# A transformer step on one core: sums of the second FFN's weights in column slices, SwiGLU values by token halves

## What was changed

The sums of the weight quarters are made in 11 column slices of 256 columns (0.5 MB, rows of 1 KB), 44 copies and 44 additions. GpSimd issues them one by one between the low parts, from the first unit of the first FFN to the last but one of the input projection: one step after each unit, two after every third. A round has eight steps; its additions use slices that earlier rounds made, and at its first step GpSimd waits for all that is under way. SyncE waits for 44 additions before the first load of a sum. In the second FFN the products gs and nu give h2 by token halves, and each half is split on its own (two high and two low parts for each group); the reciprocal of the norm is also taken by halves. The high and low parts of the ring's first two tiles come earlier within the output projection. Renamed semaphores and shifted counts that follow from this are left out below.

```diff
--- before.py
+++ after.py
@@ -127,6 +127,7 @@
 EMPTIED = ("S2", "g2", "S3", "S1", "u2", "S4")
 FIRST_EMPTIED = ("S2", "S3", "S1", "g2", "u2", "S4")
 RING6 = 6
+SLICES = DFC // 2
 AHEAD = 4


...
@@ -697,7 +698,7 @@
                     lo6_wait(sp, n - RING6)
                 sp.dma_start(raw6(n, k), src).then_inc(ring_loaded[n % RING6], 16)

-            sp.wait_ge(sums_added, 16 * 4)
+            sp.wait_ge(sums_added, 16 * 4 * SLICES)
             first_chunk = 0
             for ph in range(3):
                 for gr in range(F2_GROUPS[ph]):
...
@@ -791,33 +792,45 @@
             pool.wait_ge(xsq_step, 7 * (QT + 1))
             pool.memset(bump[:, 1:2], 0.0).then_inc(xss_ready, 1)

-            def add_to(k, src):
-                pool.dma_start(sums[k], src, accum_op=ALU.add, max_dma_last_dim=8192).then_inc(sums_added, 16)
-
-            for k, src in enumerate((up2[0:DCV], gate2[0:DCV], gate2[0:DCV], gate2[DCV:D])):
-                pool.dma_start(sums[k], src).then_inc(sums_copied, 16)
-            u0 = U_F1
-            for part_, iters in enumerate((KA // 2, KB // 2)):
-                with pool.Fori(0, iters) as i:
-                    for j in range(4):
-                        lo(u0 + j, i, 4)
-                u0 += 4 * iters
-                if part_ == 0:
-                    pool.wait_ge(sums_copied, 16 * 4)
-                    add_to(0, up2[DCV:D])
-                    add_to(2, up2[0:DCV])
-                else:
-                    pool.wait_ge(sums_added, 16 * 3)
-                    add_to(3, sums[1])
-                with pool.Fori(0, 2) as i:
-                    for j in range(4):
-                        lo(u0 + j, i, 4)
-                u0 += 8
-                if part_ == 0:
-                    pool.wait_ge(sums_added, 16 * 2)
-                    add_to(1, sums[0])
-            for u in range(U_M1, U_M3 - 1):
+            quarter = {"g1": gate2[0:DCV], "g2": gate2[DCV:D], "u1": up2[0:DCV], "u2": up2[DCV:D]}
+            counts = [0, 0]
+
+            def copied(k, src, t):
+                c = slice(2 * P * t, 2 * P * (t + 1))
+                pool.dma_start(sums[k][:, c], quarter[src][:, c]).then_inc(sums_copied, 16)
+                counts[0] += 16
+
+            def added(k, src, t):
+                c = slice(2 * P * t, 2 * P * (t + 1))
+                src = sums[src] if isinstance(src, int) else quarter[src]
+                pool.dma_start(sums[k][:, c], src[:, c], accum_op=ALU.add).then_inc(sums_added, 16)
+                counts[1] += 16
+
+            def sums_step(step):
+
+                r, q = step // 8, step % 8
+                if q == 0 and r:
+                    pool.wait_ge(sums_copied, counts[0])
+                    if counts[1]:
+                        pool.wait_ge(sums_added, counts[1])
+                if q == 0 and 0 <= r - 3 < SLICES:
+                    added(3, 1, r - 3)
+                if q == 1 and 0 <= r - 2 < SLICES:
+                    added(1, 0, r - 2)
+                if q == 2 and 0 <= r - 1 < SLICES:
+                    added(0, "u2", r - 1)
+                if q == 3 and 0 <= r - 1 < SLICES:
+                    added(2, "u1", r - 1)
+                if q >= 4 and r < SLICES:
+                    copied(*((0, "u1"), (2, "g1"), (1, "g1"), (3, "g2"))[q - 4], r)
+
+            step = 0
+            for u in range(U_F1, U_M3 - 1):
                 lo(u)
+                for _ in range(2 if u % 3 == 2 else 1):
+                    sums_step(step)
+                    step += 1
+            assert counts == [16 * 4 * SLICES, 16 * 4 * SLICES], counts
             pool.wait_ge(hi_done, U_M3)
             pool.memset(wg[:, :, 24:32], 0.0).then_inc(lo_done, 1)

...
@@ -1193,12 +1206,14 @@
                     act.wait_ge(grp_done, F2_G0 + n - RING6 + 1)
                 elif n >= 2:
                     act.wait_ge(grp_done, group(U_M4 + 2 + n) + 1)
-                act.activation(split6(whi, n, k), raw6(n, k).rearrange("p k (e n) -> p e k n", e=2), ACT.Copy).then_inc(hi_done, 1)
+                act.activation(split6(whi, n, k), raw6(n, k).rearrange("p k (e n) -> p e k n", e=2), ACT.Copy).then_inc(hi6_done, 1)

             for d in range(DC):
                 if d < 4:
                     hi(U_M4 + 4 + d)
-                if d >= 3:
+                if d in (1, 2):
+                    hi6(d - 1)
+                if d >= 5:
                     hi6(d - 3)
                 c, gain = d % 4, gn4[:, 2, d:d + 1]
                 act.wait_ge(acc_free, group(U_M4 + d) + 1)
...
@@ -1224,13 +1239,13 @@
                 if RING6 <= n + AHEAD < F2_LOADS:
                     hi6(n + AHEAD, ring_k(n + AHEAD))

-            def h2_high(ph, gr):
-
-                gi = f2_group(ph, gr)
-                act.wait_ge(g2n_ready, gi + 1)
-                act.activation(gs[:, :, HT:T], gs[:, :, HT:T], ACT.Silu).then_inc(silu_done, 1)
-                act.wait_ge(h_ready, DFC + gi + 1)
-                act.activation(h2h[:, 2 * gr:2 * gr + 2, :], h2f[:, 2 * gr:2 * gr + 2, :], ACT.Copy).then_inc(hh_done, 1)
+            def h2_high(ph, gr, half):
+
+                gi, c = f2_group(ph, gr), slice(2 * gr, 2 * gr + 2)
+                act.wait_ge(h_ready, DFC + 2 * gi + (1 if half == low else 2))
+                act.activation(h2h[:, c, half], h2f[:, c, half], ACT.Copy).then_inc(hh_done, 1)
+
+            low, high = slice(0, HT), slice(HT, T)

             for ph in range(3):
                 for gr in range(F2_GROUPS[ph]):
...
@@ -1245,17 +1260,21 @@
                                 act.wait_ge(acc_free, F2_G0 + f2_emptied(*before, "u2"))
                             act.activation(s1[:, :, :], bank[:, 4:6, 0:HT], ACT.Copy).then_inc(s1_done, 1)
                         if name == "g2" and gi == 0:
-                            act.wait_ge(f2_ms, 1)
+                            act.wait_ge(fms_ready, 1)
                             act.activation(nrr[:, :], nrr[:, :], ACT.Sqrt).then_inc(std_ready, 1)
                         if name == "S3":
                             act.wait_ge(acc_free, F2_G0 + f2_emptied(ph, gr, "g2"))
                             act.activation(gs[:, :, 0:HT], gs[:, :, 0:HT], ACT.Silu).then_inc(silu_done, 1)
-                    h2_high(ph, gr)
+                        if name == "S4":
+                            h2_high(ph, gr, low)
+                    act.wait_ge(g2n_ready, gi + 1)
+                    act.activation(gs[:, :, high], gs[:, :, high], ACT.Silu).then_inc(silu_done, 1)
+                    h2_high(ph, gr, high)
                 for dp in range(DC // 2):
                     for q in range(2):
                         next_hi(f2_down(ph, dp, q))

-            act.wait_ge(fms_ready, 1)
+            act.wait_ge(fms_ready, 2)
             act.activation(st5[:, :], st5[:, :], ACT.Sqrt).then_inc(fstd_ready, 1)
             act.wait_ge(fr_ready, 1)
             for t in range(QT + 1):
...
@@ -1842,13 +1861,13 @@
                         xs.did(ins)
                     else:
                         ins.then_inc(ssq_ready, 1)
-                if d >= 4:
-                    lo6(d - 4)
+                if d in (2, 3, 5, 6):
+                    lo6(d - (2 if d < 4 else 3))

             lo6(4)
             lo6(5)
-            dve.wait_ge(f2_sums, 1)
-            ts(two(nrr[:, :]), bank[:, 2:4, 0:HT], 1.0 / D, EPS, ALU.mult, ALU.add).then_inc(f2_ms, 1)
+            dve.wait_ge(fst_done, 1)
+            ts(two(nrr[:, :]), bank[:, 2:4, 0:HT], 1.0 / D, EPS, ALU.mult, ALU.add).then_inc(fms_ready, 1)
             low, high = slice(0, HT), slice(HT, T)
             A, B, C, E = (bank[:, k:k + 2, 0:HT] for k in (4, 6, 0, 2))

...
@@ -1860,11 +1879,11 @@
             def scale_of(half):
                 return rr[:, half].unsqueeze(1).to_broadcast([P, 2, HT])

-            def h2_low(ph, gr):
+            def h2_low(ph, gr, half):

                 gi, c = f2_group(ph, gr), slice(2 * gr, 2 * gr + 2)
-                dve.wait_ge(hh_done, DFC + gi + 1)
-                tt(h2l[:, c, :], h2f[:, c, :], h2h[:, c, :].bitcast(F32), ALU.subtract).then_inc(hl_done, 1)
+                dve.wait_ge(hh_done, DFC + 2 * gi + (1 if half == low else 2))
+                tt(h2l[:, c, half], h2f[:, c, half], h2h[:, c, half].bitcast(F32), ALU.subtract).then_inc(hl_done, 1)

             for ph in range(3):
                 for gr in range(F2_GROUPS[ph]):
...
@@ -1896,6 +1917,8 @@
                             dve.wait_ge(acc_free, F2_G0 + f2_emptied(ph, gr, "S3"))
                             tt(nu[:, :, high], s3[:, :, :], C, ALU.add).then_inc(acc_free, 1)
                             tt(gs[:, :, low], A, scale_of(low), ALU.mult).then_inc(acc_free, 1)
+                            ms.did(dve.reciprocal(rr[:, high], nrr[:, high]))
+                            ms.wait()
                             ms.did(ts(nrr[:, :], rr[:, :], -0.5, None, ALU.mult))
                         elif name == "S3":
```

(32 more changed lines are left out.)

## The computation

```python
def rmsnorm(x, g):
    xf = x.astype(jnp.float32)
    y = xf * lax.rsqrt(jnp.mean(xf * xf, axis=-1, keepdims=True) + EPS)
    return (y * g.astype(jnp.float32)).astype(x.dtype)

def half_ffn(x, g, w_gate, w_up, w_down):
    h = rmsnorm(x, g)
    return x + 0.5 * ((jax.nn.silu(h @ w_gate) * (h @ w_up)) @ w_down)
...
        xp = half_ffn(xp, norm_ffn1[l], ffn1_w_gate[l], ffn1_w_up[l], ffn1_w_down[l])
...
        xp = xp + mp
...
        xp = half_ffn(xp, norm_ffn2[l], ffn2_w_gate[l], ffn2_w_up[l], ffn2_w_down[l])
...
    y_prompt = rmsnorm(xp, norm_final)
```

## Baseline

| | before |
|---|---|
| median of 3 runs | 1416.95 us |
| profiled execution, its own time | 1417.68 us |
| its span | 1415.9 us |
| TensorE busy (matmul) | 1343.7 us, 95% |
| VectorE busy | 735.6 us, 52% |
| ScalarE busy | 555.7 us, 39% |
| GpSimd busy | 396.9 us, 28% |
| mean granted TensorE clock | 0.983 |
| DMA traffic | 215.45 MB, mean 152 GB/s |
| software queue (GpSimd's issues) | 5904 packets, 79.69 MB, 19.0% of 16 engines |

### Its profile

The page is one execution under the profiler, slowest core; times in us unless marked ns, Lnnn a source line. Parts: engine busy times, 40 slices in busy tenths (PEclk is TensorE's granted clock), DMA queues, the critical chain, the costliest instruction groups (busy, mean ns, idle before and its releaser), DMA issues.

```text
span 1415.9 us, 26772 instructions
## 1 busy us (share of the span) xinstructions
PE 1343.7 (95%) x11340; PEld 1285.0 (91%) x11340; DVE 735.6 (52%) x1125; ACT 555.7 (39%) x864; POOL 396.9 (28%) x225
## 2 busy tenths in 40 slices
PE   6999979998799999999989999999989999999997
PEld 5999979997799999999965569999989999999997
DVE  4777234231023437854757752333687746664765
ACT  5777422220222223212367754332645414432431
POOL 4330244450534435444124435444200000000000
PEclk9999989999899999999999999999999999999998
DMA  8539953389762396324453433323445534553511
GB/s 295 213 118 342 329 177 96 99 193 223 195 172 89 96 238 216 93 86 123 140 175 120 179 124 102 90 89 104 134 135 172 160 115 137 177 164 90 171 53 61
DMA packets 138071, 215.45 MB, mean 152 GB/s; under 512 B 5926, under 2 KB 129546, under 8 KB 132420
## 3 DMA queue, kind: packets, MB, share of 16 engines
q1 hardware_dynamic: 131852, 134.48, 30.6%
q0 software_dynamic: 5904, 79.69, 19.0%
q10 hardware_dynamic: 232, 0.09, 0.0%
HBM read 210.49 MB, written 54.09 MB: 187 GB/s over the span
## 4 chain that ended last, share of the span: by engine, by line
PE 50%; issue 25%; POOL 10%; DVE 6%; ACT 4%; DMA 3%; SPq 0%; POOLq 0%; ACTq 0%; DVEq 0%
PE bank L2085 22%; PE bank L2432 11%; POOL wlo L741 8%; PE bank L2454 7%; PE bank L1947 3%; PE bank L2022 3%; DVE wlo L1811 1%; DMA w<-w_cmpv 1%; DMA raw<-w_mix_in 1%; PE bank L2211 1%; POOL sm L833 1%; PE bank L2238 1%; ACT whi L1196 1%; ACT sm L1077 1%; DVE h2f L1915 1%
## 5 line engine op out<-in xcount | busy, mean ns | idle before, releaser
L741 POOL TENSOR_TENSOR wlo<-raw,whi 128x1024 fp32r<-128x1024 f32 (+3 forms) x121 | 295.7, 2448 | 455.0 <-ACT whi L889 454.6
L889 ACT ACTIVATE whi<-raw 128x1024 fp32r<-128x1024 f32 (+3 forms) x122 | 127.0, 1045 | 418.2 <-PE bank L2085 311.3
L2085 PE MATMUL bank<-xh,whi 128*128 128x260 f32 x1312 | 267.1, 285 | 8.0 <-POOL wlo L741 7.4
L2085 PE MATMUL bank<-xh,wlo 128*128 128x260 f32 x1312 | 265.8, 284 | 0.0
L2085 PE MATMUL bank<-xl,whi 128*128 128x260 f32 x1312 | 265.6, 284 | 0.0
L2085 PEld LDWEIGHTS bank<-xh,whi 128*128 128x128 f32 x1312 | 204.2, 190 | 8.9 <-issue 7.8
L2085 PEld LDWEIGHTS bank<-xh,wlo 128*128 128x128 f32 x1312 | 203.8, 190 | 0.0
L2085 PEld LDWEIGHTS bank<-xl,whi 128*128 128x128 f32 x1312 | 203.6, 190 | 0.0
L1811 DVE TENSOR_TENSOR wlo<-raw,whi 128x1024 fp32r<-128x1024 f32 (+1 forms) x101 | 120.3, 1198 | 28.6 <-ACT whi L1196 28.6
L1196 ACT ACTIVATE whi<-raw 128x1024 fp32r<-128x1024 f32 (+1 forms) x101 | 102.0, 1035 | 82.9 <-PE bank L2454 61.6
L1379 DVE TENSOR_TENSOR tmp<-bank,rr 128x520 f32<-128x520 f32 x44 | 30.8, 700 | 142.8 <-PE bank L2085 142.8
(11 more groups left out here) (421 smaller groups left out, 2988.6 us busy)
## 6 DMA issues: line engine op xcount, KB each, us to landing
raw<-weight_sum SPq DMA_DIRECT2D x44, 512.0 KB, 3.9
raw<-w_mix_in SPq DMA_DIRECT2D x17, 1024.0 KB, 5.1
weight_sum<-ffn_w_up POOLq DMA_DIRECT2D x3, 5632.0 KB, 35.7
weight_sum<-ffn_w_gate POOLq DMA_DIRECT2D x3, 5632.0 KB, 58.1
raw<-ffn_w_gate SPq DMA_DIRECT2D x11, 1024.0 KB, 5.4
raw<-ffn_w_up SPq DMA_DIRECT2D x11, 1024.0 KB, 5.4
weight_sum<-weight_sum POOLq DMA_DIRECT2D x2, 5632.0 KB, 34.7
raw<-ffn_w_gate SPq DMA_DIRECT2D x22, 512.0 KB, 3.9
```

What stands on the lines that cost most here:

```text
L741: pool.tensor_tensor(tile(wlo, w, k, u), raw_tile(u), tile(whi, w, k, u).bitcast(F32), ALU.subtract)\
L889: act.activation(dst, src, ACT.Copy).then_inc(hi_done, 1)
L2085: ins = pe.matmul(acc(g)[:, h, :], w[:, u % WS, c, :], x[:, h * HT:(h + 1) * HT], start=(c == 0 and n == 0), stop=(c == k - 1 and n == 2))
```

## Forecast, written ahead of the run

The prediction took TensorE to bound the kernel, with losses beside the big copies. From 1417 us it took 27 us for the first FFN and 3 us for the second, giving 1387 us, range 1379 to 1404.

## Measured

The edit saved 2.4% of the run time.

The changed kernel took 1382.3 us (median of 4 runs, 1380.04 to 1383.8) beside 1416.06 us of the kernel before (median of 4 runs, one more than in the section on the kernel before). The ratio is 0.9762, with a 95% interval of 0.9744 to 0.9779: 33.8 us less.

A forecast was written before the change was run, and what follows sets the result against it.

The forecast's parts named there:

- the first FFN's part: First FFN: with sums in slices, about 27 of the 29.4 us missing in three stretches were expected back.
- three stretches of the first FFN: First FFN: TensorE ran 261, 103 and 77 matmuls where 336, 168 and 185 were due; 29.4 us missing.
- The reason I gave for the waits: First FFN: late weight loads, as 5.5 MB copies and additions fill DMA engines (share 1.04) and GpSimd stands until sums land.
- The price of the issues: GpSimd: 88 slice issues at 1.2 to 1.6 us, some 120 us, within an idle share over half; off the path.
- my four stretches: The three first-FFN stretches that lost matmuls, and an undisturbed one of 30 us with 252 matmuls, 8.4 per us.
- about 3 us: Second FFN: return expected from halving the reciprocal and h2 tiles and taking the first two ring tiles earlier.
- the first group's wait of 2.4 us for ScalarE: Second FFN: first group was said to wait 2.4 us for ScalarE's split value, other waits being as short.
- The strongest way to the other side: 1 KB rows slow additions; GpSimd waits lose 3 us in each of 13 rounds, clock 6 us: 1432 us; slower, chance 0.07.

## Afterwards

### Why the prediction was right, and where it missed

The forecast was 1387 us, in the range 1379 to 1404, with 27 us from the first FFN and 3 us from the second. Measured were 1382.3 us. The direction and the place were right; the split between the two parts was not: alone they brought 23.5 and 12.4 us. One came out too low and the other too high, so part of the closeness of the sum is luck.

**Main cause: weight loads that starved behind whole transfers of 5.5 MB in large packets.** With the sums made in slices and the second FFN as before, the kernel took 1394.0 us in place of 1417.5 us, 23.5 of the 33.8 us. That several megabytes under way hurt is not enough of a reason: the changed kernel with eight whole transfers set apart, about one at a time, took 1418.5 us (with the second FFN's gain in it), and with the same bytes in the same stretches in column slices, in packets of 1 and 4 KB, 1387.9 us. Slices of whole rows, whose copies run in packets of 32 KB, took 1379.4 us. The packet counts of the kernel before fit: in 26 us the sums' queue moved 640 packets of 8 KB and the loads' queue 639 of 1 KB, and a load of 1.5 MB took 39.7 us to land. Turn about by packets, a load of small packets gets little beside large ones until the other transfer ends. That cutting the transfers mends this is shown, and with slices of 0.5 MB at the places of the change even copies in packets of 32 KB did no harm. That small packets would mend it in a whole transfer isn't shown by a run. What speaks for it: single whole additions in packets of 8 KB, though longer (33 to 36 us), stopped TensorE for lack of a weight tile once in six, and whole copies in packets of 44 KB (20 to 21 us) each time in four, if at other places of the first FFN.

**The size of the first FFN's part (27 us forecast) was about right, by two errors that offset each other.** Matmuls missing in three stretches of the first FFN were counted as 29.4 us to win; when the last down tiles of the first FFN began, 31.1 us had been gained, as one more stretch (145 to 185 us: 297 matmuls before, 312 after) had its share. Then 5.7 us went again by the output projection, most or all of it where the first FFN joins the mixer, which I hadn't foreseen, and 25.4 us were left.

**The reason I gave for the waits was half wrong.** I wrote that GpSimd itself stands until a sum has landed. The trace of before has no such wait: GpSimd waits there for ScalarE's high parts alone, and ScalarE for the loads (64.0 us for `ffn_w_down`). I also wrote that the transfers fill the DMA engines. That isn't enough of a reason: in the changed kernel TensorE ran all its 169 matmuls between 290 and 310 us at a DMA share of 1.10. It was in the main the late load. In the hole from 310 to 330 us ScalarE stood 12.3 us for a weight load, so the hidden values' high part behind it came late, and VectorE's operations of 0.70 us on these values then took 3.1 and 3.5 us beside GpSimd's low parts.

**The price of the issues was too high.** I put 88 issues at some 120 us, by the large additions' 1.2 to 1.6 us. A copy of 0.5 MB took 0.62 to 0.65 us to issue, an addition 1.04 to 1.39 us in the median, by my estimate 81 us for the 88; GpSimd's busy time rose by 60.8 us. I had its idle share as over half, but in two of my four stretches it was less (22.02 us busy of 40, 14.14 of 22). The cost stayed off the path even so.

**The step that failed is "about 3 us" for the second FFN.** With the whole transfers at their old places and only the split by token halves and what goes with it, the kernel took 1405.0 us, 12.4 us less. I had priced the first group's wait of 2.4 us for ScalarE and other waits as short. That wait didn't even shrink (3.0 us after the change); and it is no split value that ScalarE makes there, as I wrote, but a copy of a product. The loss was in every group: the tail of one group (empty the last product, SiLU, product, high part of all of h2) stood in front of the next tiles' high and low parts on two engines that work in order, and it came to 0.87 us for each step from one group to the next (20.98 us a group before, 20.11 us after). With 4, 4 and 3 groups in its three phases there are eight such steps, by this 7.0 us. Another 0.4, 0.4 and 2.0 us went within the three down products (46.0, 46.0 and 36.0 us from first to last start before, 45.6, 45.6 and 34.0 us after). The waits view put only 3.8 us down to these steps, as seven waits. The count of matmuls would have shown them: 646 in the 80 us from 1200 us of before, 669 in the matching 80 us of after. With h2 split as a whole again the changed kernel takes 1389.9 us, 7.6 us more. How the rest of the 12.4 us divides between the reciprocal by halves and the earlier first weight tiles stays open.

**The strongest way to the other side did not come.** It was that additions with rows of 1 KB are so slow that GpSimd stands 3 us at each of 13 rounds. It stood 11.8 us for sums in all, 7 times, 2.3 us at most, and the waits view has no wait of TensorE for its low parts.

**What was given back where the first FFN joins the mixer.** The waits view of the changed kernel has 4.2 us in which TensorE waits for VectorE's `xl` (the low part of x), and between 544 and 559 us it has 72 matmuls where 126 were due (8.4 per us), 6.4 us, at a granted clock of 0.89. VectorE's timeline there (start, us, what, idle before):

```profile
532.56 2.39 DVE L1346 SCALAR_TENSOR_TENSOR xl<-xT,gn,xh 128x520 fp32r<-128x520 f32 x1 [11.13 <-ACT xh L925]
534.87 0.69 DVE L1412 SCALAR_TENSOR_TENSOR xT<-bank,xT 128x520 f32<-128x520 f32 x1
535.59 6.19 DVE L1335 TENSOR_TENSOR tmp<-xT 128x520 f32<-128x520 f32 x1
541.81 0.70 DVE L1339 TENSOR_TENSOR tmp<-tmp,tmp 128x520 f32<-128x520 f32 x1
```

and GpSimd's:

```profile
535.00 2.82 POOL L742 TENSOR_TENSOR wlo<-raw,whi 128x1024 fp32r<-128x1024 f32 x1
537.35 1.45 POOL L806 DMA_DIRECT2D weight_sum<-weight_sum  x1
538.02 3.19 POOL L742 TENSOR_TENSOR wlo<-raw,whi 128x1024 fp32r<-128x1024 f32 x1
```

A load of the mixer's weights kept ScalarE 17.0 us, its high part of x (`xh`) stood behind that load, and then VectorE's square of 0.70 us took 6.19 us beside two low parts of GpSimd. The hole is there in all four kernels that have sums under way at this place (waits of 2.2 to 4.6 us for `xl`). None of the four kernels whose sums were done before it lists such a wait. In the two of these with the transfers set apart, TensorE was busy in 74.95 of the 75 us around the join and in 89.95 of 90 us, and the mixer's first loads landed in 8.6 us, in place of 14.7 to 15.6 us. That sums under way bring the hole is shown so far; how much of it is the late load and how much the stretched square was only read from the timeline, and a pause of the slices at the join was not tried.

### What to carry to other kernels

Background DMAs that share the engines with a stream of tile loads are judged by packet size and by length, not by their bytes or by the share of busy DMA engines alone: compare the packet counts of the queues in a stretch where a load is late. If the counts are equal and the sizes are not, cut the transfer into short ones, whole rows if the issuing engine's time matters, and set them apart. Setting whole transfers apart without cutting them can be worse than stacking them (1418.5 us beside 1405.0 us here). And count a stage's matmuls against those of an undisturbed stretch of the same length: small waits that return in every group show there, and hardly in a list of the longest waits.

### What the runs showed of the hardware

- Within a whole transfer, two DMA queues took turns packet by packet at both sizes of the other queue's packets: beside 8 KB 640 against 639 in 26 us of the kernel before and 339 against 336 in 14 us of the kernel with whole transfers apart, beside 44 KB 71 against 70 in 9 us of the latter. The loads' packets had 1 KB.
- The additions that were issued together landed one after the other (35.7 and 64.4 us after their issue), and so did the four copies (24.6, 40.7, 58.1 and 75.0 us). Alone, a whole copy took 20.2 to 20.8 us and a whole addition 32.6 to 35.5 us.
- The column slices of 0.5 MB ran in 128 packets of 4 KB as a copy and in 512 of 1 KB as an addition, those of whole rows in 16 of 32 KB and in 128 of 4 KB.
- An issue on GpSimd costs by the shape of what it moves: a copy of 0.5 MB in rows of 1 KB 0.62 to 0.65 us, in whole rows 0.51 to 0.54 us; an addition 1.04 to 1.39 us against 0.82 to 1.07 us (medians).
- VectorE operations of 0.70 us with both inputs in SBUF took 3.3 us beside one low part of GpSimd (from 499.16 us of the changed kernel) and 6.19 us beside two. The Trainium skill, page "GPSIMD Engine Reference", section "Specifications", says that GpSimd shares its SBUF interfaces with VectorE and contends with instructions that have two SBUF inputs; this trace agrees.
